# A ring of gathered expert rows: Gelu, gates and the matmuls after them by twos in place of fours

**Profile.** How to read it: one execution, slowest core, us unless ns; L and a number is a source line. 1 busy time by engine, 2 the same in 40 slices (tenths; PEclk the granted TensorE clock), 3 DMA queues, 4 the chain that set the end, 5 groups by cost and what they waited for, 6 DMA issues and landing times. The chain is left out here.

```text
span 4089.3 us, 33879 instructions
## 1 busy us (share of the span) xinstructions
PE 3179.9 (78%) x11216; PEld 1972.1 (48%) x11216; DVE 2556.7 (63%) x5477; ACT 1022.1 (25%) x2085; POOL 1178.9 (29%) x1039
## 2 busy tenths in 40 slices
PE   6858779966998588976899569976899767875665
PEld 6736546733665255643566236643566333542222
DVE  2264664387547866488545865578564876578565
ACT  2122133113411234112321133212431123211111
POOL 0022121122223322333322323233332323334443
PEclk8979979978999889987899789997899878997878
DMA  4577766768898887987989889988889877889997
GB/s 147 191 284 293 287 246 247 261 231 319 327 338 338 315 330 301 348 325 303 381 339 342 317 315 352 341 341 307 344 317 355 327 307 296 332 346 359 395 384 318
DMA packets 181036, 1282.43 MB, mean 314 GB/s; under 512 B 21120, under 2 KB 21376, under 8 KB 27904
## 3 DMA queue, kind: packets, MB, share of 16 engines
q0 software_dynamic: 147456, 1073.81, 68.2%
q1 hardware_dynamic: 31104, 198.07, 13.0%
q10 hardware_dynamic: 2304, 8.39, 0.5%
HBM read 1271.80 MB, written 8.39 MB: 313 GB/s over the span
## 5 line engine op out<-in xcount | busy, mean ns | idle before, releaser
L1143 PE MATMUL acc<-ring,diag 128*128 128x512 f32 x3072 | 1651.4, 689 | 691.2 <-ACT diag L882 635.8
L351 POOL DMA_INDIRECT ring<-in_peer,idx x1024 | 1176.5, 1149 | 2879.8 <-PE acc L1143 2552.5
L648 DVE CUSTOM_DVE_ANT_0 ring<-ring,H 128x1024 f32<-128x1024 f32 x1024 | 1234.9, 1222 | 369.7 <-DMA ring<-in_peer,idx 363.5
L1143 PEld LDWEIGHTS acc<-ring,diag 128*128 128x128 f32 x3072 | 657.3, 223 | 1507.0 <-issue 762.7
L922 PE MATMUL pD<-hTx,wst 128*128 128x256 f32 (+1 forms) x2304 | 489.0, 370 | 18.8 <-issue 6.3
L666 ACT ACT_TABLE_LOAD x264 | 338.7, 1283 | 623.1 <-DVE dots L648 385.0
L922 PEld LDWEIGHTS pD<-hTx,wst 128*128 128x128 f32 x2304 | 411.9, 199 | 97.9 <-issue 39.3
L621 DVE SCALAR_TENSOR_TENSOR XB<-ring,wgt,XB 128x1024 f32<-128x1024 f32 x256 | 329.0, 1285 | 10.4 <-DVE wgt L614 1.5
L873 ACT ACTIVATE gel<-dots 128x4 f32<-128x4 f32 x256 | 52.4, 205 | 1126.7 <-DVE dots L648 1125.4
L882 ACT ACTIVATE diag<-ident,wgt 128x128 f32<-128x128 f32 x768 | 251.7, 391 | 256.6 <-DVE wgt L614 256.3
L1108 PE MATMUL pA<-hTx,wst 128*128 128x256 f32 (+1 forms) x1152 | 230.0, 357 | 8.3 <-ACT hTx L829 7.8
(11 more groups left out here) (169 smaller groups left out, 2314.2 us busy)
## 6 DMA issues: line engine op xcount, KB each, us to landing
wst<-in_w_all SPq DMA_DIRECT2D x171, 1024.0 KB, 6.9
ring<-in_peer,idx POOLq DMA_INDIRECT x1024, 8.3
XB<-in_x SPq DMA_DIRECT2D x8, 512.0 KB, 6.2
stream<-XB ACTq DMA_DIRECT2D x8, 512.0 KB, 3.2
XB<-stream SPq DMA_DIRECT2D x8, 512.0 KB, 6.7
out<-XB ACTq DMA_DIRECT2D x8, 512.0 KB, 7.7
ar<-in_x SPq DMA_DIRECT2D x5, 512.0 KB, 3.6
ar<-stream SPq DMA_DIRECT2D x4, 512.0 KB, 3.2
```

The costliest lines, as they stand in the source:

```text
L351: pool.indirect_dma_start(ring[:, s % RING, :], None, peer[:, :], bass.IndirectOffsetOnAxis(idx[:, n % 4, k:k + 1], 0)).then_inc(s_land[s ...
L648: dve.tensor_tensor_reduce(u, u, H[:, n % 3, :], 1.0, 0.0, ALU.mult, ALU.add, dots[:, k:k + 1]).then_inc(s_dot, 1)
L1143: mm = pe.matmul(acc[:, j * 512:(j + 1) * 512], diag[:, r % RD, :], ring[:, s % RING, D + j * 512:D + (j + 1) * 512], start=(k == 0), stop ...
```

**Timings so far.**

- median of 3 runs: 4085.74 us (4079.25 to 4090.23)
- the profiled execution: 4091.1 us, span 4089.3 us
- PE busy: 3179.9 us, 78%
- DVE busy: 2556.7 us, 63%
- ACT busy: 1022.1 us, 25%
- POOL busy: 1178.9 us, 29%
- gathers on the DMA queues: 1073.81 MB, 68.2% of 16 engines' span
- all DMA: 1282.43 MB, mean 314 GB/s

**Computes.**

```python
def block(args):
    hx, ex, gx = args
    ue = u[ex]
    act = jax.nn.gelu(jnp.einsum('btd,bthkd->bthk', hx, ue).astype(jnp.float32), approximate=False)
    ve = v[ex]
    return jnp.einsum('bthk,bthkd->btd', (gx * act).astype(ve.dtype), ve)
```

**Change tried.** Gelu, the product with the gates, and the making of `diag` are done after every second slot, on two columns. On TensorE slots 4q and 4q+1 are added at step 4q+2, and slot 4q+2 at step 4q+4; before, slots 4q and 4q+1 were added at step 4q+4 and slot 4q+2 at step 4q+5. The fourth slot of each four is still added by VectorE, at step 4q+4. The ring, the bytes gathered, the number of dots, of diagonals and of matmuls are as before.

```diff
             def weights(q):
-                n, k = divmod(4 * q, SLOTS)
+                n, k = divmod(2 * q, SLOTS)
                 dve.wait_ge(s_gel, q + 1)
...
-                tt(wgt[:, k:k + 4], gel[:, k:k + 4], gt[:, k:k + 4], ALU.mult).then_inc(s_wgt, 1)
-                s = 4 * q + DS
+                tt(wgt[:, k:k + 2], gel[:, k:k + 2], gt[:, k:k + 2], ALU.mult).then_inc(s_wgt, 1)
+                if q % 2 == 0:
+                    return
+                s = 2 * q + 1
...
-                    if s % 4 == 0 and 0 < s <= TOTAL:
-                        weights(s // 4 - 1)
+                    if s % 2 == 0 and 0 < s <= TOTAL:
+                        weights(s // 2 - 1)
...
-                    if s % 4 == 3 and s < TOTAL:
+                    if s % 2 == 1 and s < TOTAL:
                         act.wait_ge(s_dot, s + 1)
...
-                        act.activation(gel[:, k - 3:k + 1], dots[:, k - 3:k + 1], ACT.Gelu).then_inc(s_gel, 1)
-                    if s % 4 == 0 and 0 < s <= TOTAL:
-                        q = s // 4 - 1
-                        c0 = 4 * q % SLOTS
+                        act.activation(gel[:, k - 1:k + 1], dots[:, k - 1:k + 1], ACT.Gelu).then_inc(s_gel, 1)
+                    if s % 2 == 0 and 0 < s <= TOTAL:
+                        q = s // 2 - 1
+                        c0 = 2 * q % SLOTS
                         act.wait_ge(s_wgt, q + 1)
-                        for j in range(3):
-                            r = 3 * q + j
+                        for j in range(2 - q % 2):
+                            r = pe_rank(2 * q + j)
...
             def back():
-                for s in range(4, TOTAL + 2):
+                for s in range(2, TOTAL + 2):
                     yield step_time(s)
-                    q = s // 4 - 1
+                    if s % 4 == 2:
+                        add_row(s - 2)
+                        add_row(s - 1)
                     if s % 4 == 0:
-                        add_row(4 * q)
-                        add_row(4 * q + 1)
-                    if s % 4 == 1:
-                        add_row(4 * q + 2)
+                        add_row(s - 2)
```

More of the change, by code:

```diff
@@ L618, in weights @@
                 dve.wait_ge(s_land[s % RING], 16 * (s // RING + 1))
-                if q:
-                    dve.wait_ge(s_vdve, q)
-                stt(out=xo, in0=ring[:, s % RING, D:2 * D], scalar=wgt[:, k + DS:k + DS + 1], in1=xo,
+                if q > 1:
+                    dve.wait_ge(s_vdve, q // 2)
+                stt(out=xo, in0=ring[:, s % RING, D:2 * D], scalar=wgt[:, k + 1:k + 2], in1=xo,
                     op0=ALU.mult, op1=ALU.add).then_inc(s_vdve, 1)
@@ L867, in back @@
                     n, k = divmod(s, SLOTS)
-                    if s % 4 == 3 and s < TOTAL:
+                    if s % 2 == 1 and s < TOTAL:
                         act.wait_ge(s_dot, s + 1)
-                        if s // 4 >= 16:
-                            act.wait_ge(s_wgt, s // 4 - 15)
+                        if s // 2 >= 32:
+                            act.wait_ge(s_wgt, s // 2 - 31)
                         tables(GEL)
-                        act.activation(gel[:, k - 3:k + 1], dots[:, k - 3:k + 1], ACT.Gelu).then_inc(s_gel, 1)
-                    if s % 4 == 0 and 0 < s <= TOTAL:
-                        q = s // 4 - 1
-                        c0 = 4 * q % SLOTS
+                        act.activation(gel[:, k - 1:k + 1], dots[:, k - 1:k + 1], ACT.Gelu).then_inc(s_gel, 1)
+                    if s % 2 == 0 and 0 < s <= TOTAL:
+                        q = s // 2 - 1
+                        c0 = 2 * q % SLOTS
                         act.wait_ge(s_wgt, q + 1)
-                        for j in range(3):
-                            r = 3 * q + j
+                        for j in range(2 - q % 2):
+                            r = pe_rank(2 * q + j)
                             if r >= RD:
```

**After the run.** The kernel needs nearly the same time, 0.32% more.

The kernel with the change took 4097.62 us (median of 9 runs), the kernel before, run beside it, 4090.1 us. The ratio over all these runs is 1.0032, with a 95% interval of 1.0018 to 1.0045 (the two medians alone give 1.0018): a small loss, where 3945 us and a clear gain had been forecast. The profiled execution has a span of 4095.8 us against 4089.3 us.

A forecast was written before the change was run, and what follows sets the result against it. It took late-freed ring places, leaving DMA engines idle, as the bound, with TensorE the other limit. About 155 us gained on some 3,870 us behind the start-up, less perhaps 15 us for table loads, gave 3945 us, range 3800 to 4080 us.

The forecast's parts named there:

- The kernel is short of places of the ring: Ring of eight places: GpSimd waits 2552.5 us for matmuls freeing a place, so gathers start late and DMA engines idle.
- The time for which a place is held falls from 1.75 to 0.5 slot periods: Ring beside the mixer: earlier release puts over one more place in flight, lifting about 330 GB/s; gain 4%, about 155 us.
- the sum: Whole kernel: about 155 us gained on some 3,870 us behind the start-up, perhaps 15 us given back, making 3945 us.
- Extra Gelus and table loads give back perhaps 15 us: ScalarE: 256 Gelus, some 50 us, and perhaps 60 table loads, some 80 us; those in the chain cost perhaps 15 us.
- The strongest way to the other side: TensorE: 256 more halts of about 0.4 us, mixer queued behind, give 4190 us; chance of slower by over 0.3%: 0.15.

**Why the prediction was wrong.**

**The main cause.** The change moved TensorE's matmuls of a slot forward in its program order, to the very step in which their diagonal is made, and that cost 227 us: with Gelu, gates and diagonals by twos but the matmuls left at their old place the kernel took 3870.67 us, with them moved forward 4097.62 us. The batches of two gained 214 us by themselves (from 4085.12 us). The two nearly cancel, and the result is 1.0032.

**Why an earlier place costs time.** TensorE, ScalarE and VectorE each go through slots and mixer work in one fixed order. Before, the first two slots of a four had their matmuls at the same step as their diagonals, and the third one step behind. The change left all three no lead, and made two halts of one. A row (the matmuls of one slot) that waits holds up the mixer's matmuls behind it; ScalarE stands at the eviction of those matmuls, with the next Gelu or diagonal behind that; VectorE stands at the Gelu, with landed slots behind it. VectorE's wait for the Gelu is 457.3 us with the change and 337.6 us with the matmuls at their old place, and the largest of ScalarE's waits for TensorE is 193.5 us in all with the change and 123.6 us without it. A timeline of the kernel after shows one turn of the loop (start, duration, engine, instruction, and in brackets what ended its idle time):

```profile
2016.19 0.20 ACT L875 ACTIVATE gel<-dots 128x2 f32<-128x2 f32 x1 [3.21 <-DVE dots L650]
2016.40 1.88 PE L1145 MATMUL acc<-ring,diag 128*128 128x512 f32 x4
2016.43 0.16 DVE L614 TENSOR_TENSOR wgt<-gel,gate 128x2 f32<-128x2 f32 x1 [0.27 <-ACT gel L875]
...
2018.11 3.62 PE L924 MATMUL pD<-hTx,wst 128*128 128x256 f32 x16
...
2021.77 0.60 ACT L706 ACTIVATE pre<-pD 128x512 f32<-128x512 f32 x1 [5.37 <-PE pD L924]
...
2022.26 0.68 ACT L884 ACTIVATE diag<-ident,wgt 128x128 f32<-128x128 f32 x2
...
2022.70 2.84 PE L1145 MATMUL acc<-ring,diag 128*128 128x512 f32 x6 [0.87 <-ACT diag L884]
```

The weights are ready at 2016.59 us, but the two diagonals start at 2022.26 us: ahead of them in ScalarE's order stands the eviction `pre<-pD`, which waits 5.37 us for TensorE's projection, and TensorE starts its rows only at 2022.70 us. TensorE was busy with rows and the projection until 2021.73 us, so this turn cost it 0.87 us. Where it has no mixer work ahead of the rows, the halts stand open, as in this piece of TensorE's timeline of the kernel after:

```profile
1814.26 5.40 PE L1145 MATMUL acc<-ring,diag 128*128 128x512 f32 x8 [3.47 <-ACT diag L884]
1821.99 1.98 PE L1145 MATMUL acc<-ring,diag 128*128 128x512 f32 x4 [2.33 <-ACT diag L884]
1828.95 3.39 PE L1145 MATMUL acc<-ring,diag 128*128 128x512 f32 x4 [4.98 <-ACT diag L884]
```

10.8 us of halts in 18 us. What the second of them waited for was VectorE's order (the same kernel, 1813 to 1833 us):

```profile
1817.00 0.20 ACT L875 ACTIVATE gel<-dots 128x2 f32<-128x2 f32 x1 [2.50 <-DVE dots L650]
...
1819.90 1.41 DVE L592 MAX8 bv<-ar 128x8 f32<-128x256 f32 x4
1821.34 0.16 DVE L614 TENSOR_TENSOR wgt<-gel,gate 128x2 f32<-128x2 f32 x1
```

The Gelu was done at 1817.20 us, but VectorE had the search for the largest scores (part of the choice of experts for a later item) ahead of the weights and made them only at 1821.34 us. So a halt lasts as long as what the two other engines have in their order ahead of the weights and the diagonals. Not every halt costs time either: VectorE was busy 19.54 of the 20 us from 1813 to 1833 us, so here it set the pace, and TensorE's halts took nothing from it.

The Trainium skill, "PSUM — Partial Sum Buffer", section "Engine vs sequencer instructions", states that the queues of ScalarE, VectorE and GpSimd are strictly first in, first out and that matmuls start in program order; by that rule, nothing could have slipped past the eviction at 2021.77 us, and the trace agrees.

The cost lies where mixer work stands between the slots, as this account asks. From the start of the dot product of slot 0 to that of slot 896, beside the mixer, the changed kernel takes 3536.6 us and the one with the matmuls at their old place 3308.2 us; over the last 127 slots, where the mixer is done, they take 324.3 and 323.3 us. There the place in the order costs nothing.

That most of it is the lead and not the number of halts was shown: with two halts in each four slots, but the matmuls one step behind their diagonals, the kernel took 3927.88 us, which is 170 of the 227 us. And the kernel before, by fours, gained 91 us (3994.08 us) when only its matmuls were put one step later. The other 57 us were not divided. A part of the 227 us, about 29 us, belongs to the border between items, where TensorE's first matmul now came ahead of VectorE's addition of the item before: with that addition two steps earlier the changed kernel took 4068.43 us.

Now the steps of the prediction.

**The kernel is short of places of the ring**: right for the kernel before, as far as a place less can tell. With 7 places in place of 8 it took 4354.27 us, 6.4% more; 9 were not tried. It was not the only limit: with the same 8 places, giving them back one step later in TensorE's order made it 91 us faster.

**The time for which a place is held falls from 1.75 to 0.5 slot periods, so over one more of the eight places is in flight, and the stretches with the mixer rise by a third of the way to 372 GB/s**: this step failed. The two terms that it counted did fall: the wait for the batch from 6.00 to 2.45 us a slot and the wait between diagonal and matmuls from 2.52 to 1.41 us, together 1.2 of a slot's 3.84 us. But the whole hold, from landing to the next gather of the place, did not (22.5 us before, 23.1 us after). With 7 places the changed kernel lost only 10 us, so there were places to spare; they were not in flight (2.06 gathers on average, 2.16 before). A slot once landed lay 10.8 us until its dot product, in place of 4.5 us. The middle of the kernel (1800 to 2400 us) went from 332 to 327 GB/s. Only the end (3700 to 4080 us), without the mixer, rose, from 372 to 396 GB/s: the last 127 slots took 324.3 us in place of 346.5 us, while the 896 before them took 3536.6 us in place of 3497.2 us. The limit had passed to the waits between the engines, and the sum priced the ring alone, as if the wait for the ring (2552.5 us for GpSimd) were an idle time that only the ring could cause. GpSimd waits for matmuls, and those wait for diagonals. That the matmuls come earlier was booked as gain alone, and it cost 227 us.

**Extra Gelus and table loads give back perhaps 15 us**: no run measured them alone, but they did not take the gain. 37 more loads (60 were guessed) at 1.283 us are 47.5 us of ScalarE's time; the kernel of 3870.67 us, with the matmuls at their old place, has every one of them. The Trainium skill, "ScalarE: Activation LUTs", section "What ACT_TABLE_LOAD costs", gives about 1283 ns for a load, and the trace agrees (1283 ns). The section adds about 1380 ns of drain to each switch of tables, and there the trace differs: ScalarE goes on within 0.02 us on both sides of this load of the kernel after.

```profile
2010.57 0.27 ACT L796 ACTIVATE ar<-pA 128x128 f32<-128x128 f32 x1
2010.86 1.28 ACT L668 ACT_TABLE_LOAD   x1
...
2012.15 0.20 ACT L875 ACTIVATE gel<-dots 128x2 f32<-128x2 f32 x1
```

**The strongest way to the other side, TensorE halting for the freshest dot with no lead and the mixer queueing behind it**: the right mechanism, given as the less likely case and sized too small. It was put at 256 more halts of 0.4 us, 100 us against a standstill; the runs show 227 us against the same kernel with the rows at their old place. TensorE's own wait for the diagonal differs by 288 us between those two (647.4 and 359.9 us).

What stays open: how the 214 us of the twos divide between places freed and lead won, since with the matmuls at their old place the twos also put the first two diagonals well ahead of them (5.1 us for the first slot of a four, 0.85 us in the kernel before). Only the kernel by fours with its matmuls one step later bears on it: lead alone was worth 91 us there, on a ring that was short. And 23 of the 214 us come from the last 127 slots (346.5 to 323.3 us), where the lead makes no difference (324.3 us without it).

**What to carry to other kernels.**

Where every engine runs a fixed order over several streams of work, a consumer's place in that order needs a lead on its producer that covers the producer's chain on the other engines. Taking a consumer forward because its data "can be ready earlier" turns that lead into a halt, and what stands behind it in the order pays: here 227 us, of which one step of lead gave back 170 us. When a batch is made smaller, make the producer earlier first and leave the consumer where it is; then move the consumer step by step and watch its idle time. And a long wait for buffers says only that buffers come back late: GpSimd waited about as long in the kernel before as in the changed one (2552.5 and 2571.3 us). A run with one buffer fewer tells cheaply whether their number holds the kernel (6.4% before the change) or not (0.2% with it).

**What the runs showed of the hardware that had not been expected.**

Part of the 227 us shows as TensorE's clock. A row's matmul took 592 ns in the median. Of the 3072 matmuls 536 took over 1000 ns in the kernel after and 340 with the rows at their old place, and every one of them lies in a stretch in which the granted clock stood at the lower of its two levels, 1.2 GHz. These stretches add up to 826 us in the kernel after and 728 us with the rows at their old place (mean granted clock 0.899 and 0.906 of full speed). TensorE's busy time falls with it, 3189.2 to 3129.5 us for the same matmuls, about 60 of the 231 us between the two spans (4095.8 and 3864.9 us).

But the clock does not go by the halts alone. The kernel before stood less ahead of its rows than the kernel after (691.2 us against 741.7 us), and yet spent more time at the lower level, 946 us, with 516 matmuls over 1000 ns and a mean clock of 0.885. What sets the difference was not tried.
